# Transposes of attention probabilities in three double groups a pair of query tiles, in place of six single ones

**Profile.** The page is one execution under the profiler, slowest core; times in us unless marked ns, Lnnn a source line. Parts: engine busy times, 40 slices in busy tenths (PEclk is TensorE's granted clock), DMA queues, the critical chain, the costliest instruction groups (busy, mean ns, idle before and its releaser), DMA issues.

```text
span 2059.3 us, 25171 instructions
## 1 busy us (share of the span) xinstructions
PE 1987.3 (97%) x9477; PEld 1648.0 (80%) x9477; DVE 1299.0 (63%) x1278; ACT 572.3 (28%) x747; POOL 861.3 (42%) x576
## 2 busy tenths in 40 slices
PE   6999999999999999999989998999999989999998
PEld 5888878888788788888867887878787868888887
DVE  4999996311648898889868874444523745666521
ACT  4000001300324333333331000333312245555511
POOL 2444455444326555555657554422123512112221
PEclk9999999999999999999999999999999999999999
DMA  4111111142111222222263443111132210000033
GB/s 138 52 50 51 41 46 42 47 122 61 47 46 59 69 87 92 76 77 92 92 235 99 156 134 112 52 31 41 31 119 56 83 35 1 11 11 1 1 133 92
DMA packets 188879, 145.29 MB, mean 71 GB/s; under 512 B 10036, under 2 KB 171777, under 8 KB 188801
## 3 DMA queue, kind: packets, MB, share of 16 engines
q1 hardware_dynamic: 187520, 141.84, 22.2%
q10 hardware_dynamic: 1280, 2.35, 0.3%
HBM read 124.25 MB, written 19.92 MB: 70 GB/s over the span
## 4 chain that ended last, share of the span: by engine, by line
PE 80%; DVE 8%; issue 4%; POOL 3%; ACT 3%; DMA 2%; SPq 0%; POOLq 0%; ACTq 0%; DVEq 0%
PE ps L633 50%; PE ps L852 18%; PE ps L1080 2%; POOL wlo L545 1%; DVE prob L2236 1%; PE ps L1113 1%; PE ps L1094 1%; PE ps L1091 1%; PE ps L1097 1%; PE ps L1088 1%; PE ps L1114 1%; PE ps L1115 1%; PE ps L1100 1%; PE ps L905 1%; DMA raw<-in_w_in 1%
## 5 line engine op out<-in xcount | busy, mean ns | idle before, releaser
L542 POOL TENSOR_TENSOR small<-ones 128x1 f32<-128x1 f32 x126 | 45.8, 363 | 771.9 <-PE ps L633 707.6
L545 POOL TENSOR_TENSOR wlo<-raw,whi 128x1024 fp32r<-128x1024 f32 (+1 forms) x122 | 340.6, 2792 | 10.2
L633 PE MATMUL ps<-xa_hi,whi 128*128 128x512 f32 x992 | 314.6, 396 | 9.5 <-DVE xa_lo L2050 4.6
L633 PE MATMUL ps<-xa_lo,whi 128*128 128x512 f32 x992 | 309.6, 391 | 0.0
L633 PE MATMUL ps<-xa_hi,wlo 128*128 128x512 f32 x992 | 309.0, 390 | 0.0
L633 PE MATMUL ps<-xb_hi,whi 128*128 128x512 f32 x768 | 241.7, 396 | 12.0 <-POOL wlo L545 5.2
L633 PE MATMUL ps<-xb_lo,whi 128*128 128x512 f32 x768 | 238.1, 391 | 0.0
L633 PE MATMUL ps<-xb_hi,wlo 128*128 128x512 f32 x768 | 237.8, 391 | 0.0
L633 PEld LDWEIGHTS ps<-xa_hi,whi 128*128 128x128 f32 x992 | 184.2, 189 | 52.0 <-DVE xa_lo L2050 5.0
L633 PEld LDWEIGHTS ps<-xa_lo,whi 128*128 128x128 f32 x992 | 187.1, 189 | 39.3
L633 PEld LDWEIGHTS ps<-xa_hi,wlo 128*128 128x128 f32 x992 | 186.8, 188 | 39.6
(11 more groups left out here) (370 smaller groups left out, 3486.7 us busy)
## 6 DMA issues: line engine op xcount, KB each, us to landing
raw<-in_w_in SPq DMA_DIRECT2D x52, 512.0 KB, 3.8
t<-in_w_mod SPq DMA_DIRECT2D x48, 256.0 KB, 2.8
f_scratch<-t SPq DMA_DIRECT2D x22, 512.0 KB, 2.7
raw<-in_w_down SPq DMA_DIRECT2D x22, 512.0 KB, 4.2
raw<-in_w_up SPq DMA_DIRECT2D x40, 256.0 KB, 3.7
w_raw<-in_w_up SPq DMA_DIRECT2D x40, 256.0 KB, 3.7
f_raw_a<-f_scratch SPq DMA_DIRECT2D x5, 1024.0 KB, 6.9
x_columns<-in_x SPq DMA_DIRECT2D x8, 512.0 KB, 4.8
```

The costliest lines, as they stand in the source:

```text
L542: nc.gpsimd.tensor_tensor(small[:, 106 + slab.slot:107 + slab.slot], ones[:, 0:1], ones[:, 0:1], ALU.mult)
L545: nc.gpsimd.tensor_tensor(lo, src, f32(hi), ALU.subtract).then_inc(split_done, 1)
L633: ins = mm(dst[j], w, r[j], start=first and f, stop=last and l)
```

**Timings so far.**

| | before |
|---|---|
| median of 3 runs | 2057.95 us (2056.73 to 2061.45) |
| profiled execution | 2061.21 us, span 2059.3 us |
| TensorE busy | 1987.3 us (97%) |
| VectorE busy | 1299.0 us (63%) |
| ScalarE busy | 572.3 us (28%) |
| GpSimd busy | 861.3 us (42%) |
| chain that ended last | PE 80%, DVE 8%, issue 4%, POOL 3%, ACT 3% |

**Reference program.**

```python
def one(qblk):
    s = jnp.einsum('bhqd,bhkd->bhqk', qblk, k).astype(jnp.float32) * scale
    p = jax.nn.softmax(s, axis=-1)
    return jnp.einsum('bhqk,bhkd->bhqd', p.astype(v.dtype), v)
```

**Modification.** The same transposes are issued in other places of TensorE's order; no other engine's program differs. Within a pair, chunks 0 and 1 now both follow the second scores product, chunks 2 and 3 the first scores product of the second tile, and chunks 4 and 5 the last scores product. At a head's begin chunks 0 and 1 stand ahead of the key products, and chunks 2 and 3 ahead of the query products. In the first output product chunks 2 and 3, and 4 and 5, stand together.

```diff
             if h:
                 pe.wait_ge(sem("s_read"), 8 * h)
                 turn(before, 0)
+                turn(before, 1)
             key_product(h, 0).then_inc(sem("kn_pe"), 1)
             key_product(h, 1).then_inc(sem("kn_pe"), 1)
-            if h:
-                turn(before, 1)
             if h == 0:
                 pe.wait_ge(pair_free[1], JOBS["heads"] // 2)
             key_product(h, 2).then_inc(sem("kn_pe"), 1)
             if h:
                 turn(before, 2)
+                turn(before, 3)
             query_product(h, 0, NOPE, 3)
-            if h:
-                turn(before, 3)
             query_product(h, 1, NOPE, 3).then_inc(sem("rope_pe"), 1)
...
                 scores(g, 0, 0, 512)
-                if g > 4 * h + 1:
-                    turn(g - 1, 0)
                 scores(g, 0, 512, 1024)
-                if g == 4 * h + 1:
-                    turn(g - 1, 0)
+                turn(g - 1, 0)
                 turn(g - 1, 1)
                 pe.wait_ge(sem("s_read"), 2 * g)
                 scores(g, 0, 1024, 1280)
+                scores(g, 1, 0, 256).then_inc(sem("s_done"), 1)
                 turn(g - 1, 2)
-                scores(g, 1, 0, 256).then_inc(sem("s_done"), 1)
                 turn(g - 1, 3)
                 scores(g, 1, 256, 768)
+                scores(g, 1, 768, 1280).then_inc(sem("s_done"), 1)
                 turn(g - 1, 4)
-                scores(g, 1, 768, 1280).then_inc(sem("s_done"), 1)
                 turn(g - 1, 5)
...
-            elif n < 4:
-                turn(15, n + 1)
+            elif n == 2:
+                turn(15, 2)
+                turn(15, 3)
             elif n == 4:
+                turn(15, 4)
                 turn(15, 5)
                 pv(15)
```

**Effect.** The kernel now needs 0.88% more time.

| | before | after |
|---|---|---|
| median of 6 runs, taken together | 2058.19 us (2055.5 to 2064.0) | 2079.61 us (2070.67 to 2080.32) |
| span of the profiled execution | 2059.3 us | 2077.7 us |
| TensorE busy | 1987.3 us (97%) | 1998.1 us (96%) |
| mean granted clock of TensorE | 0.991 | 0.988 |

The ratio is 1.0088 (95% interval 1.0064 to 1.0112): slower, by 18 us on 2058, clear of the noise though under one per cent. The medians are 21 us apart. Two of the six runs of after took 2070.67 and 2072.57 us with a mean granted clock of 0.993 and 0.991; the other four took 2079.54 to 2080.32 us with 0.986 to 0.990.

What follows compares the result with a forecast made beforehand. The prediction took TensorE as nearly unbroken in the attention stage but tied to ScalarE's copies and VectorE's subtractions. It counted 10 us of waits in pairs and 5 us at head changes, and forecast 2071 us, between 2063 and 2078.

Steps and rivals of the forecast that it cites:

- joining groups of transposes saves nothing: Attention stage: 0.11 us per transpose in groups of two or four alike, so a break between groups has no price.
- a steady pair (the third and fourth of a head) loses 0.23 us ahead of chunk 3: Steady pairs: chunk 1's subtraction ends 2.6 us after the group begins, so chunk 3 starts at about 1728.05, not 1727.82.
- the products with v stall about 0.75 us: Steady pairs: the products with v ask for chunk 5 at 3.5 us, but it is released only at 4.25 us.
- The sum from chunk 4's start to the release: Steady pairs: delay, copy, subtraction, the maximum of 1.49, chunk 5's subtraction and release, put at 4.25 us.
- a steady pair lost 0.77 us, not 1.0: Third and fourth pairs of a head: each was predicted to lose 1.0 us by the waits for chunks 3 and 5.
- the second pair of a head 0.33, not 0.5: Second pair of a head: predicted to lose 0.5 us, because its chunk 3 comes 0.24 earlier.
- four heads lost 7.4, not 10: Pairs of all heads: predicted loss of 2.5 us a head, 10 us in four.
- the first query product at a head change now stands behind the wait for chunk 1's subtraction: Three head changes: that product, six of 0.23 us, comes behind the wait and leads to the rotary chain: 1.3 us.
- The 0.3 us for a later scaling of the probabilities: Head changes: 0.3 us for a later scaling of the probabilities, beside 1.3 us for the query product.
- the price of the longer wait: Head changes: the wait with the query product behind it was put at 1.3 us; no clock term was given.
- the predicted terms, 10 and 5 us: Attention stage: 10 us lost in the pairs of four heads and 5 us at three head changes.
- The direction: Whole kernel: slower, given a chance of 0.89, against 0.07 for the same and 0.04 for faster.

**Why the kernel became slower, and which steps of the prediction held.**

The kernel became slower because the new places of the transposes make TensorE wait for the subtractions of VectorE (12.43 us of the 18.70 that the stage gained), and because its clock falls more often at the head changes, where one of these waits now lasts 2.05 us (the other 6.27). Work put into that wait, with the order unchanged, kept the clock up. A chunk is a group of four or two transposes; chunks 0 to 5 serve one pair of query tiles. From the traces, one execution of each kernel:

| | us |
|---|---|
| pairs, four heads (36.43 on average, 34.25 before) | 8.70 |
| head changes, order alone (32.20, 36.65, 32.22 with dummy products in the longest wait, against 30.97, 35.40 and 30.97 before at full clock) | 3.73 |
| head changes, clock (7.70 after, 1.43 before) | 6.27 |

The full-clock length of the third change of before is taken to be that of the first, which has the same work but for the loads of weights; with chunk 3 alone put back behind the first query product these two took 30.82 and 30.78 us at full clock, which bears that out.

- That joining groups of transposes saves nothing held. A transpose of 128 columns cost 0.109 us in a group of eight, as in groups of four and two.
- That a steady pair (the third and fourth of a head) loses 0.23 us ahead of chunk 3 held. TensorE waited for a subtraction there, and with the stall at the products with v removed a steady pair took 12.06 to 12.15 us against 11.83 before.
- That the products with v stall about 0.75 us because chunk 5's subtraction stands behind a maximum held in its mechanism; the size was off. Letting ScalarE and VectorE take chunk 5 ahead of the exponential and the maximum, with TensorE's order unchanged, brought a steady pair from 12.6 us to between 12.06 and 12.15: the stall was worth 0.45 to 0.54. The sum from chunk 4's start to the release was put at 4.25 us, though its terms add up to 4.18, and it measured 3.94 (1731.02 to 1734.96): durations as the timeline shows them overlap, so a subtraction listed at 0.69 let the next operation begin after 0.61. So a steady pair lost 0.77 us, not 1.0, and the second pair of a head 0.33, not 0.5; four heads lost 7.4, not 10.
- That the first query product at a head change now stands behind the wait for chunk 1's subtraction, at 1.3 us each, held in mechanism and nearly in size. The idle time ahead of chunk 3 grew from 0.78 to 2.05 us; with the clock kept up a change took 1.24 us more, and with chunk 3 alone put back behind that product the loss was gone (30.82 and 35.23 us). The 0.3 us for a later scaling of the probabilities held as well: the idle time ahead of chunk 0 went from 0.40 to 0.73. It came behind all four heads, 1.3 us together, which the table counts with the pairs.
- The step that missed is the price of the longer wait: the prediction took it as time lost once, at a constant clock. After the idle 2.05 us TensorE ran on at 1.2 GHz for a while at all three changes of the profiled execution (query products 0.43 us apart, not 0.23), 1.6 us each, and at two of them the products with v slowed too, 1.5 us each. With seven dummy products in the same wait, which left the order as it was, the clock stayed at 1.00 and the three changes were 7.70 us shorter together. The fall in the products with v also occurs before, once in its three changes; that the longer wait makes it likelier is not shown.

By waits alone the traces give 2058.2 + 8.7 + 3.7 = 2070.6 us, beside 2071 us that were predicted. That these meet is in part luck, for the predicted terms, 10 and 5 us, add up to 2073, and the larger was 2.6 too high. By its ratio the kernel after takes 2076 us, inside the range of 2063 to 2078, while the median of its runs, 2079.61 us, is above it; the two runs at a clock of 0.991 and 0.993 took 2072.57 and 2070.67 us. The direction held. The clock, which the sum left out, is half as large as all the waits, and that the range still holds 2076 owes something to waits that were put too high.

**What to carry to other kernels.**

Work on TensorE that waits for another engine should stand behind all work that needs no wait: one chunk of four transposes moved ahead of a product of 1.4 us cost 1.2 us at each head change, and then the clock. Before chunks are put together, follow each result through the order of work on the engines that finish it; a subtraction of 0.42 us behind a maximum of 1.48 us was worth about 0.5 us a pair. Ask of a new wait not only how long it is but whether TensorE is busy in it.

**What the runs showed of the hardware.**

The clock fell where TensorE had stood idle, but not each time. Ahead of the query products it had been idle for 2.04 to 2.07 us at nine head changes of three profiles (the kernel after, the new order at the head changes alone, and the kernel after with chunk 5 copied and subtracted ahead of the exponential and the maximum). At six of them those products then ran at 1.2 GHz, at two more the clock fell only in the products with v, and at one it did not fall. Of twelve head changes with an idle time of 0.44 to 0.78 us there (the kernel before, the new order in the pairs alone, dummy products in the wait, chunk 3 put back) ten stayed at 1.00. So a short wait is no warrant either: the kernel before fell at its third change, in the products with v, after an idle time of 0.83 us, and that cost 1.43 us. Such an idle time of 0.83 to 0.86 us stands ahead of the products with v at all 21 changes, and the clock fell there at six. What decides whether a given wait is followed by a fall stays open.

The Trainium skill (TensorE: Matmul & The Clock Gate, section "The HAM clock gate") says that the array's clock has two levels, 1.2 and 2.4 GHz, and that how busy TensorE has been sets which one. The traces agree: in unbroken stretches, products of 512 columns started 0.43 us apart at the one level and 0.23 at the other.

Going from transposes to products and back showed no price: 0.109 us a transpose in groups of two, four or eight.
